# The first block of the last output product moved into the heads' turns of a two-layer block

**Profile.** One profiled execution on the slowest core, in us unless ns is written; L12 is line 12 of the kernel. 1 busy time (PEld: TensorE's weight loads), 2 busy tenths in 40 slices (PEclk: granted clock), 3 DMA queues, 4 the chain that ended last, 5 costly groups with the idle time before them and its releaser, 6 DMA issues.

```text
span 2338.8 us, 33230 instructions
## 1 busy us (share of the span) xinstructions
PE 2144.7 (92%) x13270; PEld 1913.9 (82%) x13270; DVE 1359.4 (58%) x1772; ACT 1138.1 (49%) x1526; POOL 38.9 (2%) x60
## 2 busy tenths in 40 slices
PE   4989999999999998999999978999799998888996
PEld 3768898789999887999988867787698998776885
DVE  5864755444665555666664445777755544665454
ACT  5832445544553344444435446667454345564333
POOL 0000000000000000000000000010000000000000
PEclk8889999999999999999999998999899999999998
DMA  9933533335785554555545552445354554223652
GB/s 350 334 137 107 192 133 109 108 127 182 269 285 183 180 190 143 181 167 179 166 154 191 189 196 101 157 173 180 113 177 136 166 186 138 88 90 125 198 191 79
DMA packets 204233, 394.62 MB, mean 169 GB/s; under 512 B 6726, under 2 KB 25916, under 8 KB 201692
## 3 DMA queue, kind: packets, MB, share of 16 engines
q1 hardware_dynamic: 199584, 369.78, 47.4%
q0 software_dynamic: 2880, 17.40, 2.0%
q10 hardware_dynamic: 1660, 5.90, 0.6%
HBM read 390.89 MB, written 2.16 MB: 168 GB/s over the span
## 4 chain that ended last, share of the span: by engine, by line
PE 71%; ACT 10%; DVE 10%; issue 6%; DMA 1%; ACTq 1%; DVEq 0%; POOL 0%; POOLq 0%
PE ps L1662 11%; PE ps L1664 11%; PE ps L1663 11%; PE ps L1650 10%; PE ps L1651 10%; PE ps L1652 10%; ACT w_hi L402 4%; DVE w_lo L924 3%; ACT actf L738 2%; PE ps L1732 1%; PE ps L1733 1%; DMA tables<-in_tables 1%; ACT actf L859 1%; PE ps L1824 1%; DVE sm L1489 1%
## 5 line engine op out<-in xcount | busy, mean ns | idle before, releaser
L924 DVE TENSOR_TENSOR w_lo<-raw,w_hi 128x1024 fp32r<-128x1024 f32 (+1 forms) x708 | 850.3, 1220 | 765.5 <-ACT w_hi L402 764.9
L402 ACT ACTIVATE w_hi<-raw 128x1024 fp32r<-128x1024 f32 (+1 forms) x708 | 730.1, 1052 | 738.8 <-PE ps L1664 368.0
L1662 PE MATMUL ps<-act,w_hi 128*128 128x256 f32 x2048 | 587.3, 287 | 5.1 <-DVE w_lo L924 3.8
L1664 PE MATMUL ps<-act,w_lo 128*128 128x256 f32 x2048 | 580.8, 284 | 0.0
L1663 PE MATMUL ps<-act,w_hi 128*128 128x256 f32 x2048 | 580.7, 284 | 0.0
L1662 PEld LDWEIGHTS ps<-act,w_hi 128*128 128x128 f32 x2048 | 393.1, 192 | 9.6 <-DVE w_lo L924 4.6
L1663 PEld LDWEIGHTS ps<-act,w_hi 128*128 128x128 f32 x2048 | 393.0, 192 | 2.9 <-issue 2.2
L1664 PEld LDWEIGHTS ps<-act,w_lo 128*128 128x128 f32 x2048 | 392.9, 192 | 0.0
L1650 PE MATMUL ps<-w_hi,act 128*128 128x512 f32 (+1 forms) x896 | 354.1, 395 | 23.7 <-DVE act L1356 12.6
L1651 PE MATMUL ps<-w_lo,act 128*128 128x512 f32 (+1 forms) x896 | 349.3, 390 | 0.0
L1652 PE MATMUL ps<-w_hi,act 128*128 128x512 f32 (+1 forms) x896 | 349.2, 390 | 0.0
(11 more groups left out here) (285 smaller groups left out, 2446.1 us busy)
## 6 DMA issues: line engine op xcount, KB each, us to landing
raw<-in_ssd_w_in SPq DMA_DIRECT2D x80, 1024.0 KB, 5.1
raw<-in_w_in SPq DMA_DIRECT2D x72, 1024.0 KB, 5.1
raw<-in_w_ada SPq DMA_DIRECT2D x48, 1024.0 KB, 5.8
raw<-in_dsa_w_in SPq DMA_DIRECT2D x36, 1024.0 KB, 5.0
raw<-in_ssd_w_out SPq DMA_DIRECT2D x32, 1024.0 KB, 5.0
raw<-in_dsa_w_out SPq DMA_DIRECT2D x32, 1024.0 KB, 5.1
raw<-in_w_out SPq DMA_DIRECT2D x16, 1024.0 KB, 5.1
raw<-in_w_proj_a SPq DMA_DIRECT2D x12, 1024.0 KB, 5.1
```

The costliest lines, as they stand in the source:

```text
L402: e.activation(w_hi[:, u % SPLIT, :, :w], raw[:, t % RAW, 2 * h:2 * h + 2, :w], ACT.Copy).then_inc(hi_done, 1)
L924: e.tensor_tensor(w_lo[:, u % SPLIT, :, :w], raw[:, t % RAW, 2 * h:2 * h + 2, :w], w_hi[:, u % SPLIT, :, :w].bitcast(F32), ALU.subtract).t ...
L1662: e.matmul(o, wh, hi, start=first and f % 2 == 0, stop=False, skip_group_check=True)
L1664: ins = e.matmul(o, wl, hi, start=False, stop=last and f % 2 == 1, skip_group_check=True)
```

**Old kernel.**

- time, median of 3: 2343.94 us
- profiled execution, span: 2338.8 us
- TensorE matmul busy: 2144.7 us (92%)
- VectorE busy: 1359.4 us (58%)
- ScalarE busy: 1138.1 us (49%)
- mean granted TensorE clock: 0.966 of full speed
- chain that ended last: TensorE 71%, ScalarE 10%, VectorE 10%

**Reference program.**

```python
q_lat = jnp.einsum('bthd,hcd->bthc', (c_q @ w_uq).reshape(b, L, 32, 128), w_uk)
# per block of 128 tokens: softmax of q_lat . c_kv over the selected keys
o_lat = lax.map(block, ...)                      # 64 keys of each token, by index scores
o = jnp.einsum('bthc,hcv->bthv', o_lat, w_uv).reshape(b, L, 4096)
return (o * jax.nn.silu(gate)) @ w_out           # w_out is 4096 x 2048
```

**Change tried.** In turns 2 to 7 two units of the output product's first block run beside the four units of q, k and v. Their weights share tiles with those of k and v: one half of a tile is 256 rows of the output weight, the other half the weight of k or of v. q, k and v now all go to banks 0 and 1, each after the copy of the one before it; the first block of the output product keeps banks 2 and 3 through the turns. Turn 8 runs two units of the first block and two of the second. The loops over turns are written out. After the turns 48 units are left where there were 60. The diff, cut:

```diff
     blocks("lat_gate", 6, 4)
     for b in range(8):
         tiles.append(("head_q", b, 0, 1, CB))
-        tiles.append(("head_kv", b, 0, 4, CB))
-    blocks("lat_out", 4, 8)
+        if b < 2:
+            tiles.append(("head_kv", b, 0, 4, CB))
+        else:
+            tiles.append(("head_outk", b, 0, 3, CB))
+            tiles.append(("head_outv", b, 0, 3, CB))
+    order = [(0, 6)] + [(1, j) for j in range(7)] + [(0, 7), (1, 7)] + [(b, j) for b in (2, 3) for j in range(8)]
+    for b, j in order:
+        tiles.append(("lat_out", b, j, 1, CB))
     return tiles
...
+    FIRST_UNIT = [2 * TILES.index(("head_q", t, 0, 1, CB)) for t in range(8)]
+    FIRST_UNIT += [2 * FIRST["lat_out"], 2 * FIRST["lat_out"] + 4]
...
+            if seg in ("head_outk", "head_outv"):
+                w = a["dsa_w_uk_2"] if seg == "head_outk" else a["dsa_w_uv_2"]
+                k0 = 512 * (b - 2) + 256 * (seg == "head_outv")
+                return [(0, 2, rows(a["dsa_w_out_2"], k0, 0, CB, 2))] + [(2 + c, 1, four_heads(w, c)) for c in range(2)]
...
@@ ScalarE
+                def read(part, name):
                     if project:
-                        w = actf[:, k * 3072 + part * 1024:k * 3072 + (part + 1) * 1024]
-                        e.wait_ge(units_used, 2 * FIRST["head_q"] + 2 + part + 4 * t)
-                        e.activation(w.rearrange("p (b c) -> p b c", b=2), ps[:, bank:bank + 2, :],
+                        w = actf[:, (t % 2) * 3072 + part * 1024:(t % 2) * 3072 + (part + 1) * 1024]
+                        last = (2, units - 2 if units == 6 else units - 1, units)[part]
+                        e.wait_ge(units_used, FIRST_UNIT[t] + last)
+                        e.activation(w.rearrange("p (b c) -> p b c", b=2), ps[:, 0:2, :],
                                      ACT.Copy).then_inc(S[name], 1)
                 soft(1)
                 turn(0)
-                splits(ahead, 1, i, 8)
+                splits(ahead, 1)
+                read(0, "hq_read")
                 soft(2)
-                splits(ahead + 1, 1, i, 8)
                 turn(1)
-                read(0, 0, "hq_read")
+                splits(ahead + 1, 1)
                 high(0)
+                if units == 6:
+                    splits(ahead + 2, 1)
                 soft(3)
                 turn(2)
-                splits(ahead + 2, 1, i, 8)
+                read(1, "hk_read")
+                splits(ahead + units - 3, 1) if units == 6 else splits(ahead + 2, 1)
                 high(1)
-                read(1, 2, "hk_read")
-                splits(ahead + 3, 1, i, 8)
                 turn(3)
-                read(2, 0, "hv_read")
+                if units == 6:
+                    splits(ahead + 4, 1)
+                read(2, "hv_read")
+                splits(ahead + units - 1, 1)
                 high(2)
                 soft(0, project, t)
                 high(3)
 
-            HEAD = 2 * FIRST["head_q"] + 4
-            heads_turn(0, 0, HEAD, 0, softmax=False)
-            heads_turn(1, 1, HEAD + 4, 0)
-            with e.Fori(1, 3) as i:
-                for k in range(2):
-                    heads_turn(2 * i + k, k, HEAD + 4 * k, i)
-            heads_turn(6, 0, HEAD + 24, 0)
-            heads_turn(7, 1, HEAD + 28, 0)
-            heads_turn(8, 0, HEAD + 32, 0, project=False)
-
-            splits(2 * FIRST["lat_out"] + 8, 56)
+            for t in range(9):
+                heads_turn(t)
+
+            splits(2 * FIRST["lat_out"] + 8, 44)
...
@@ VectorE
                 norm(0)
                 top(1)
-                splits(ahead, 1, i, 8)
+                splits(ahead, 1)
                 norm(1)
                 top(2)
-                splits(ahead + 1, 1, i, 8)
+                splits(ahead + 1, 1)
                 gate(0)
                 norm(2)
+                if units == 6:
+                    splits(ahead + 2, 1)
                 top(3)
                 rest(0)
                 gate(1)
                 norm(3)
-                splits(ahead + 2, 1, i, 8)
+                splits(ahead + units - 3, 1) if units == 6 else splits(ahead + 2, 1)
                 rest(1)
-                splits(ahead + 3, 1, i, 8)
+                if units == 6:
+                    splits(ahead + 4, 1)
                 gate(2)
                 rest(2)
+                splits(ahead + units - 1, 1)
                 top(0, project, t)
                 gate(3)
                 rest(3)
 
-            HEAD = 2 * FIRST["head_q"] + 4
-            heads_turn(0, 0, HEAD, 0, softmax=False)
-            heads_turn(1, 1, HEAD + 4, 0)
-            with e.Fori(1, 3) as i:
-                for k in range(2):
-                    heads_turn(2 * i + k, k, HEAD + 4 * k, i)
-            heads_turn(6, 0, HEAD + 24, 0)
-            heads_turn(7, 1, HEAD + 28, 0)
-            heads_turn(8, 0, HEAD + 32, 0, project=False)
+            for t in range(9):
+                heads_turn(t)
 
             u0 = 2 * FIRST["lat_out"]
-            add = residual("lat_out", "half_read")
-            for b in range(4):
-                splits(u0 + 16 * b + (4 if b else 8), 16 if b else 12)
-                add(b, b % 2)
+            for b, (n, done) in enumerate(((14, 18), (2, 20), (16, 36), (12, 52))):
+                splits(u0 + (8, 22, 24, 40)[b], n)
+                e.wait_ge(units_used, u0 + done)
+                for tt in range(2):
+                    v = x[:, tt, 512 * b:512 * b + 512]
+                    e.scalar_tensor_tensor(out=v, in0=v, scalar=ALPHA, in1=ps[:, 2 - 2 * (b % 2) + tt, :], op0=ALU.mult,
+                                           op1=ALU.add).then_inc(dve_freed if tt else S["half_read"], 1)
                 piece_stats(b, "lat_out", b, S["fin_dve"])
...
@@ TensorE
                 def product(m):
 
+                    filled = project and t > 1
                     if not project:
-                        gemm(u0 + m, 1, gated, 0, True, kc0=2 * m, starts=m == 0, ends=False)
+                        if m == 0:
+                            e.wait_ge(S["ho_lo"], 28)
+                        if m == 2:
+                            e.wait_ge(S["hv_read"], 8)
+                        if m < 2:
+                            gemm(u0 + m, 1, gated, 2, True, kc0=24 + 2 * m, starts=False, ends=False)
+                        else:
+                            gemm(u0 + m, 1, gated, 0, True, kc0=2 * m - 4, starts=m == 2, ends=False)
                     elif m < 2:
                         if m == 0:
                             e.wait_ge(S["hv_read"], t)
-                        gemm(u0 + m, 1, lat, 0, False, i, 8, kc0=2 * m, starts=m == 0, ends=m == 1)
+                        gemm(u0 + m, 1, lat, 0, False, kc0=2 * m, starts=m == 0, ends=m == 1)
                     elif m == 2:
-                        e.wait_ge(S["hk_read"], t)
-                        gemm(u0 + 2, 1, lat, 2, False, i, 8, kc0=4)
+                        e.wait_ge(S["hq_read"], t + 1)
+                        gemm(u0 + 2 + filled, 1, lat, 0, False, kc0=4)
                     else:
-                        e.wait_ge(S["hq_read"], t + 1)
-                        gemm(u0 + 3, 1, lat, 0, True, i, 8, kc0=4)
+                        e.wait_ge(S["hk_read"], t + 1)
+                        gemm(u0 + 3 + 2 * filled, 1, lat, 0, True, kc0=4)
+
+                def output(m):
+
+                    if project and t > 1:
+                        kc = 4 * (t - 2) + 2 * m
+                        e.wait_ge(S["ho_lo"], kc + 2)
+                        gemm(u0 + 2 + 2 * m, 1, gated, 2, True, kc0=kc, starts=kc == 0, ends=False)
                 product(0)
                 turn(0)
                 scores(2)
@@ -2151,33 +2176,30 @@
                 mix(0)
                 turn(1)
                 scores(3)
-                product(2)
+                output(0)
                 mix(1)
                 turn(2)
+                product(2)
+                mix(2)
+                output(1)
+                turn(3)
                 product(3)
-                mix(2)
-                turn(3)
-                scores(0, project, t, w_next)
-                scores(1, project, t, w_next)
                 mix(3)
-
-            HEAD = 2 * FIRST["head_q"]
-            heads_turn(0, 0, HEAD, 0, attend=False)
-            heads_turn(1, 1, HEAD + 4, 0)
-            with e.Fori(1, 4) as i:
-                for k in range(2):
-                    heads_turn(2 * i + k, k, HEAD + 4 * k, i)
-            e.wait_ge(S["hv_read"], 8)
-            e.wait_ge(S["hk_read"], 8)
-            e.wait_ge(S["ho_lo"], 16)
-            heads_turn(8, 0, HEAD + 32, 0, project=False)
-
+                scores(0, project, t)
+                scores(1, project, t)
+
+            pair_free(BI["lat_out"])
+            for t in range(9):
+                heads_turn(t)
+
+            u0 = 2 * FIRST["lat_out"]
+            gemm(u0 + 4, 12, gated, 0, True, kc0=4, starts=False, ends=False)
             e.wait_ge(S["ho_lo"], 32)
-            u0 = 2 * FIRST["lat_out"]
```

(60 more changed lines are left out.)

**Predicted.** The prediction took the VectorE-ScalarE ping-pong, not TensorE, to set a turn (23.5 us). 40 us in six turns, plus 4 in the other turns, less 32 from the tail, gave 12 us longer: 2356 us, range 2334 to 2370.

**After the run.** New time over old: 1.0098, so slower.

The changed kernel takes 2367.54 us, the median of four runs (2362.42 to 2369.07), against 2344.93 us: a ratio of 1.0098, interval 1.0074 to 1.0122. It is slower by 22.6 us. The forecast was 2356 us and slower, in a range of 2334 to 2370.

What follows compares the result with a forecast made beforehand.

Steps and rivals of the forecast that it cites:

- The direction: Whole kernel: turns lose more than the tail gains, 12 us longer; slower was given 0.48.
- The tail: Output product after the turns: 12 units of 12 matmuls leave it, 2.69 us each, so it loses 32 us.
- Six turns with added units: Turns with two output units each: about 30 us a turn, 6.7 more, 40 us in six turns.
- The path: Turn's order: third split pair before third softmax; v product behind output unit and k's copy; last pair delays next mask.
- One link named in the forecast: In a turn, the v product waits for the copy of k from the shared banks; no size of its own.
- The turns without added units: Turns given no output units: about 4 us longer in all, since k waits for the copy of q.
- What the added splits cost: ScalarE and VectorE in-order queues: two split pairs a turn, 2.2 us each, 4.4 us where nothing hides them.
- The other side: Six turns: units and splits fit idle time, each grows only 3 us, 2332 us; faster by over 0.5% given 0.23.

**Why the prediction was right, and where its sizes were off.**

**The main cause.** The change was slower because of the room that it made for the moved work: q, k and v were put into two shared banks, and all three engines into an order that goes with that. In the new order a turn's chain holds a third split pair (ScalarE's rounding of a unit and VectorE's remainder) ahead of its last exponential and, behind it, an output unit, the v product, the copy of v and the last pair; a turn took 30.68 us where it had taken 23.44. The moved work alone did not need that. With the order of before, k in banks of its own and the same two output units in each of six turns, the kernel took 2329.5 us, 0.9933 of the time before, and a turn 26.57 us. The same kernel in the new order took 2360.5 us and 30.68 us a turn, and with the banks shared as well, which is the change, 2367.5.

By the traces, from the start of turn 0 to the last matmul: units alone -14.6 us, the new order +31.4, the shared banks in that order +3.8, together the 20.6 us by which this stretch grew. These shares hold for this sequence of steps. Taken the other way, the shared banks in the old order and without added units cost 58.4 us, the new order then gave back 13.0 and the added units 24.8. So the order and the sharing together are the cost, 35.2 us with the units in and 45.4 without; how they divide it depends on which comes first, and sharing with the added units in the old order was not run. The two profiled executions lie 26.9 us apart, since the turns also began 6.6 us later in the one after, behind stages whose code is the same.

**The direction, right.** It was forecast that the turns would lose more than the tail gained. The tail, the output product after the turns, lost 32 us, as forecast from 12 units of 2.69 us: from turn 7's first mask to the last matmul it went from 190.1 to 157.7 us.

**Six turns with added units: 6.7 us more each forecast, 7.24 measured.** 23.44 became 30.68, so 43 us for 40. The path was also the one forecast: the third split pair ahead of the turn's last softmax, the v product behind an output unit, the copy of v and the last pair ahead of the next turn's mask. From a turn's last exponential to the next turn's first mask the chain takes 12.1 us where it took 7.1, and the third split pair is the other 2.2. One link named in the forecast was not on this path: the v product's wait for the copy of k, since with k in banks of its own the turn stayed 30.68 us.

**The turns without added units: 4 us in all forecast, 9.5 measured.** This is the term that was mis-sized. Turn 0 went from 16.5 to 20.2 us and turn 1 from 22.6 to 28.4; turn 8 and the tail together matched. The forecast had put the 4 us down to k's wait for the copy of q. The waits on the shared banks did cost about that: with k in banks of its own and all else as in the change the two turns took 17.4 and 27.4 us, 3.8 less. The other 5.7 us are the new order, which these turns run too and for which the forecast had put nothing. In turn 0, which has no softmax, both can be seen. The chain of the profile after has all three copies in a row:

```profile
1963.17 1.03 ACT actf L898
...
1967.42 1.03 ACT actf L898
...
1971.55 1.02 ACT actf L898
1972.58 0.96 ACT w_hi L417
1973.56 1.23 DVE w_lo L938
1974.78 0.48 DVE actf L1495
```

Each product waits for the copy before it, some 4.2 us from copy to copy, and the last split pair stands behind the copy of v. Before the change no copy is in this chain, and the last pair starts as the v product ends:

```profile
1962.24 1.06 ACT w_hi L402
...
1963.33 1.23 DVE w_lo L924
1964.55 0.48 DVE actf L1486
```

**What the added splits cost: up to 4.4 us a turn was allowed for them, where nothing hides them; in the order of before the units with their pairs cost 3.1.** That is 26.57 less 23.44. The forecast put part of the longer turn down to these pairs and named sharing as one item of several. With the shared banks and the new order and no added unit a turn was already 28.9 us (2389.0 us in all), and with sharing alone, in the old order, 30.5 (2403.4). The new order is a partial repair of sharing: the output units stand between the products while the copies run, and with them in place, giving k its own banks changed nothing (30.68 us both ways). The Trainium skill, "PSUM — Partial Sum Buffer", section "Engine vs sequencer instructions", says that the queues of ScalarE and VectorE are strict FIFO. The trace agrees: in the profile after, just ahead of a turn's first mask, VectorE stood idle for 2.02 us before a subtraction whose input ScalarE made behind the copy of v and the rounding of a unit.

**The other side.** Named as the strongest way to a faster kernel was that the two units fall into TensorE's idle time and a turn grows by only 3 us, for 2332 us. With k in banks of its own and the order of before that is what happened: 3.1 us a turn and 2329.5 us. The Trainium skill, "Perfetto Trace Analysis", section "Optimization Strategy", says that stretches limited by different engines may gain from being interleaved. Here it was a gain when the order was kept and none when it was changed: 0.9933 and 1.0061 of the time before, with the same units interleaved.

**What stays open.** The order was changed on TensorE, ScalarE and VectorE at once and put back at once; how much of the 4.1 us a turn belongs to which queue was not tried. The granted clock is no part of it in the turns looked at: the output unit and the v product on the chain ran at 0.23 to 0.24 us a matmul in both. The two kernels with the added units and k in banks of its own leave out part of the first output block, since no free banks are left to accumulate it, so the faster one is no version to use: what it shows is the cost of the moved work, not a time that a correct kernel reached. Writing the turns out was not tried alone; before the change, turns 6 and 7, which ScalarE and VectorE ran outside their loops, took 23.2 to 23.3 us and the turns inside 23.45 to 23.7, so little is to be expected there.

**What to carry to other kernels.**

Before work is moved into a stage with idle time on one engine, ask what it takes besides that engine: here two banks, and taking them from k turned two products that ran side by side with their copies into a row of product, copy, product. Count the links between the last step of one turn and the first of the next in each engine's order; a split pair or a product that moves to the other side of that point is paid in every turn. And price the two halves of such a change apart, the room made and the work moved: the move alone was worth 16 us here, and making the room, which is the shared banks with their order, cost 38.

**What the runs showed of the hardware.**

TensorE's granted clock was lower in the kernels whose turns left it idle for longer. Before the change it was idle for 4.4 us of a turn and with the units alone for 2.3, and the clock over the six turns was 1.00 in both. After the change it was idle for 5.0 us at 0.94, in the run with sharing and the new order but no added units 6.5 at 0.85, and with sharing alone 8.6 at 0.88, so the one does not follow the other strictly. One place in the profile after (PE, PEld, DVE, ACT and POOL busy, then the granted clock, DMA share and GB/s):

```profile
2066.57:2068.57 2.00, 0.19 (x2) 0.19 (x3) 1.29 (x5) 0.64 (x3) 0.00 (x0) 1.00 0.90 289
2068.57:2070.57 2.00, 2.00 (x10) 1.82 (x10) 1.00 (x4) 0.89 (x5) 0.00 (x0) 0.54 0.59 178
2070.57:2072.57 2.00, 2.00 (x13) 2.00 (x13) 0.56 (x1) 1.41 (x3) 0.00 (x0) 0.61 0.00 0
2072.57:2074.57 2.00, 2.00 (x18) 1.95 (x17) 1.93 (x6) 0.49 (x1) 0.00 (x0) 1.00 0.00 0
```

TensorE was busy for 0.19 of 2 us, and in the 4 us that followed it was granted 0.54 and 0.61 of full speed, near the lower of its two levels (1.2 of 2.4 GHz). Here the loss is off the chain: the copy of q that waited for these matmuls ended at 2075.10, and the exponential behind it at 2075.25 still waited for VectorE's maximum. In the two runs with sharing and no added units it is partly on the chain: in one turn of each, TensorE's links of the chain that ran at the lower clock (0.21 us a matmul in place of 0.12, 0.43 in place of 0.23) add some 1.6 us with the new order and 2.2 with the old, by the durations of the same links at full speed. That is an estimate; it is under a third of the 5.5 and 7.1 us by which these turns are longer than before.
